# Router logits of a mixture of experts: the product over four column groups of TensorE, partial sums folded while the logits are turned

### What does this kernel compute?

```python
def hier_moe(x, w_group, b_group, w_router, b_router, w_gate, w_up, w_down):
    t = x.reshape(bsz * s, d)                                  # 512 x 1024
    g_prob = softmax((t @ w_group) + b_group, axis=-1)         # 4 group logits
    g_w, g_idx = lax.top_k(g_prob, 1)
    e_logits = ((t @ w_router) + b_router).reshape(n_tok, 4, 4)  # 16 expert logits
    e_logits = take_along_axis(e_logits, idx, axis=1)[:, 0]
    e_w, e_idx = lax.top_k(softmax(e_logits, axis=-1), 2)
    ...
    hid = silu(einsum('td,edf->tef', t, w_gate)) * einsum('td,edf->tef', t, w_up)
    hid = hid * combine[:, :, None]
    return einsum('tef,efd->td', hid, w_down).reshape(bsz, s, d)
```

### Which lines change?

The router weights are padded with zero columns from 20 to 32. K-tile k goes to column group k % 4, so that its result lies on PSUM partitions 32 * (k % 4) and the 31 after it; each group sums two k-tiles. ScalarE copies all 128 partitions. Instead of a transpose, an ordinary matmul with the copied partial sums as weights and the constant `fold` as the streamed operand turns the logits and adds the four groups. `fold` (128 x 20, four identity blocks one below the other) is made in setup by three additions on VectorE.

```diff
@@ setup, VectorE
                 dve.tensor_copy(neg_bf[:, :], C["neg_row"]).then_inc(vector.done, vector.step())
+                dve.tensor_tensor(fold[:, :], C["ident"][:, 0:NR], C["ident"][:, 32:32 + NR], ALU.add).then_inc(vector.done, vector.step())
+                for at in (64, 96):
+                    dve.wait_ge(vector.done, vector.n)
+                    dve.tensor_tensor(fold[:, :], fold[:, :], C["ident"][:, at:at + NR], ALU.add).then_inc(vector.done, vector.step())
@@ moe
-        w_rt = sb("w_rt", [P, KD, NR])
+        w_rt = sb("w_rt", [P, KD, 32])
@@ route_and_experts, TensorE
                 for k in range(KD):
-                    engine = (scalar, vector)[k % 2]
+                    engine, group = (scalar, vector)[k % 2], k % 4
                     pe.wait_ge(engine.done, engine.at(f"hT{k}"))
-                    m = mm(bank[0][0:NR, :], w_rt[:, k, :], h2T[:, k, :], k == 0, k == KD - 1)
+                    m = mm(bank[0][32 * group:32 * group + 32, :], w_rt[:, k, :], h2T[:, k, :], k < 4, k >= 4)
                 m.then_inc(tensor.done, tensor.step("logitsT"))
                 pe.wait_ge(scalar.done, scalar.at("logitsT"))
                 for i in range(NT):
-                    m = pe.transpose(bank[1][:, i * NR:(i + 1) * NR], logitsT[0:NR, i * P:(i + 1) * P], C["ident"][0:NR, 0:NR])
+                    m = mm(bank[1][:, i * NR:(i + 1) * NR], logitsT[:, i * P:(i + 1) * P], fold[:, :], True, True)
                 m.then_inc(tensor.done, tensor.step("logits"))
@@ route_and_experts, ScalarE
-                act.activation(logitsT[0:NR, :], bank[0][0:NR, :], ACT.Copy).then_inc(scalar.done, scalar.step("logitsT"))
+                act.activation(logitsT, bank[0][:, :], ACT.Copy).then_inc(scalar.done, scalar.step("logitsT"))
@@ layout, host
-"w_router": tiles(router),
+"w_router": tiles(np.concatenate([router, np.zeros((L, D, 32 - NR), np.float32)], -1)),
```

More of the change, by code:

```diff
@@ L172, in build @@
         order_bf = sb(top, "order_bf", [P, 2, P], BF16)
+        fold = sb(top, "fold", [P, NR])
         cos_t = sb(top, "cos_t", [P, T])
@@ L186, in pcol @@
             return par[:, PARAMS[name][0] + i:PARAMS[name][0] + i + 1]
-        setup(nc, A, known, seen, C, const, ident_bf, neg_bf, ccols, token_bf, order_bf, cos_t, sin_t, rows1, rows2, x_tm, h_tm, ms, eps)
+        setup(nc, A, known, seen, fold, C, const, ident_bf, neg_bf, ccols, token_bf, order_bf, cos_t, sin_t, rows1, rows2, x_tm, h_tm, ms, eps)
         for layer in range(L):
@@ L192, in build @@
                    arena, x_tm, h_tm, ms, eps)
-            moe(nc, A, known, seen, layer, bank, C, ccols, token_bf, order_bf, par, pcol, x_tm, h_tm, ms, eps)
+            moe(nc, A, known, seen, layer, bank, fold, C, ccols, token_bf, order_bf, par, pcol, x_tm, h_tm, ms, eps)
         NAMED[0] = ""
@@ L231, in normalise, with setup @@
         dve.scalar_tensor_tensor(out, x, ms[:, 2 * NT + i:2 * NT + i + 1], gain, ALU.mult, ALU.mult).then_inc(vector.done, vector.step(f"h{i}"))
-def setup(nc, A, known, seen, C, const, ident_bf, neg_bf, ccols, token_bf, order_bf, cos_t, sin_t, rows1, rows2, x_tm, h_tm, ms, eps):
+def setup(nc, A, known, seen, fold, C, const, ident_bf, neg_bf, ccols, token_bf, order_bf, cos_t, sin_t, rows1, rows2, x_tm, h_tm, ms, eps):
     with ExitStack() as ctx:
@@ L1110, in mixers, with moe @@
         record(seen, steps)
-def moe(nc, A, known, seen, layer, bank, C, ccols, token_bf, order_bf, par, pcol, x_tm, h_tm, ms, eps):
+def moe(nc, A, known, seen, layer, bank, fold, C, ccols, token_bf, order_bf, par, pcol, x_tm, h_tm, ms, eps):
     with ExitStack() as ctx:
@@ L1172, in route_and_experts @@
     match, idx1, rows_of, counts, weight = (B[n] for n in ("match", "idx1", "rows_of", "counts", "weight"))
-    cf, logitsT, either = B["cf"], B["logitsT"], B["either"]
+    cf, logitsT, either, fold = B["cf"], B["logitsT"], B["either"], B["fold"]
     rank = ccols[:, COLS["rank"][0]:COLS["rank"][0] + EG].rearrange("p (o e) -> p o e", o=1).to_broadcast([P, NT, EG])
@@ L1792, in layout @@
     arrays = {"x": a["x"].reshape(T, D), "positions": a["positions"], "const": const, "ccols": ccols, "params": par,
-              "ffn_gain": a["norm_ffn_g"].reshape(L, D), "w_router": tiles(router), "w_moe": np.concatenate([gu, dn], 1), "final_norm_g": a["final_norm_g"],
+              "ffn_gain": a["norm_ffn_g"].reshape(L, D), "w_router": tiles(np.concatenate([router, np.zeros((L, D, 32 - NR), np.float32)], -1)), "w_moe": np.concatenate([gu, dn], 1), "final_norm_g": a["final_norm_g"],
               "w_in": slots, "w_uq": tiles(uq), "w_ukv": ukv, "w_out": w_out}
```

### Where does the old version spend its time?

The page is one execution under the profiler, slowest core; times in us unless marked ns, Lnnn a source line. Parts: engine busy times, 40 slices in busy tenths (PEclk is TensorE's granted clock), DMA queues, the critical chain, the costliest instruction groups (busy, mean ns, idle before and its releaser), DMA issues. The chain is left out here.

```text
span 1178.4 us, 12046 instructions
## 1 busy us (share of the span) xinstructions
PE 1003.1 (85%) x4288; PEld 686.3 (58%) x4289; DVE 642.8 (55%) x941; ACT 519.2 (44%) x886; POOL 246.7 (21%) x188
## 2 busy tenths in 40 slices
PE   2999999997897599999179999999879849999960
PEld 2787676554463466676067866764536526776630
DVE  5784244445322677776469723455361256777736
ACT  5545333635212366564264443345451125555622
POOL 1553213305000111110244331231230010111001
PEclk9999999999898799999689999999999978999985
DMA  5436102200305899994562711211030188999925
GB/s 194 165 98 259 36 19 72 107 1 1 125 1 197 341 351 409 416 415 192 179 221 77 263 72 36 72 36 72 1 125 1 47 332 330 394 413 418 361 80 216
DMA packets 45662, 210.42 MB, mean 179 GB/s; under 512 B 4256, under 2 KB 8608, under 8 KB 29216
## 3 DMA queue, kind: packets, MB, share of 16 engines
q1 hardware_dynamic: 38688, 184.45, 40.4%
q0 software_dynamic: 6912, 25.17, 5.8%
HBM read 171.85 MB, written 37.75 MB: 178 GB/s over the span
## 5 line engine op out<-in xcount | busy, mean ns | idle before, releaser
L1484 DVE TENSOR_TENSOR gu_lo<-w_gu,gu_hi 128x2048 fp32r<-128x2048 f32 x64 | 146.5, 2291 | 88.3 <-ACT gu_hi L1356 88.3
L1081 POOL TENSOR_TENSOR w_lo<-ring,w_hi 128x512 fp32r<-128x512 f32 x104 | 138.6, 1341 | 259.4 <-ACT w_hi L671 259.2
L425 PE MATMUL bank<-hT_hi,w_hi 128*128 128x512 f32 x416 | 175.4, 422 | 10.5 <-ACT conv L671 5.5
L425 PE MATMUL bank<-hT_lo,w_hi 128*128 128x512 f32 x416 | 163.8, 394 | 0.0
L425 PE MATMUL bank<-hT_hi,w_lo 128*128 128x512 f32 x416 | 163.6, 393 | 0.0
L1356 ACT ACTIVATE gu_hi<-w_gu 128x2048 fp32r<-128x2048 f32 x64 | 122.3, 1913 | 75.7 <-PE bank L1253 75.7
L1253 PE MATMUL bank<-w_down,hidT 128*128 128x512 f32 x256 | 115.4, 593 | 1.5 <-ACT hidT L1381 1.5
L1253 PE MATMUL bank<-gu_hi,xT_hi 128*128 128x512 f32 x256 | 105.6, 412 | 6.4 <-DVE xT_lo L1489 6.4
L1244 POOL DMA_INDIRECT xe<-h,idx x32 | 41.8, 1306 | 295.4 <-DVE ye L1551 213.5
L1253 PE MATMUL bank<-gu_hi,xT_lo 128*128 128x512 f32 x256 | 102.3, 400 | 0.0
L1253 PE MATMUL bank<-gu_lo,xT_hi 128*128 128x512 f32 x256 | 101.9, 398 | 0.0
(11 more groups left out here) (242 smaller groups left out, 1655.8 us busy)
## 6 DMA issues: line engine op xcount, KB each, us to landing
w_gu<-in_w_moe SPq DMA_DIRECT2D x64, 1024.0 KB, 11.3
w_down<-in_w_moe SPq DMA_DIRECT2D x32, 1024.0 KB, 7.4
ring<-in_w_in SPq DMA_DIRECT2D x24, 1024.0 KB, 4.9
y<-ye SPq DMA_DIRECT2D x32, 512.0 KB, 6.3
y<-zeros SPq DMA_DIRECT2D x2, 5120.0 KB, 19.9
residual<-arena SPq DMA_DIRECT2D x2, 2048.0 KB, 11.8
ring<-in_w_out SPq DMA_DIRECT2D x4, 1024.0 KB, 4.8
arena<-residual SPq DMA_DIRECT2D x2, 2048.0 KB, 8.0
```

The lines of the kernel that those rows point to most:

```text
L425: return pe.matmul(out, lhsT, rhs, start=start, stop=stop, skip_group_check=True)
L1081: pool.tensor_tensor(w_lo[:, n % 2, HALF[part], :], ring[:, slot % 2, HALF[part], at:at + P], w_hi[:, n % 2, HALF[part], :].bitcast(F32), ...
L1484: tt(w_lo[:, part, :], w_gu[:, e % GU_AHEAD, part, :], w_hi[:, part, :].bitcast(F32), ALU.subtract).then_inc(vector.done, vector.step(f"w_ ...
```

### How long did it take before?

| | before |
|---|---|
| time, median of 3 runs | 1181.3 us (1179.66 to 1181.9) |
| profiled execution, its own time | 1180.15 us |
| span in the profile | 1178.4 us |
| PE (matmul) busy | 1003.1 us, 85% |
| DVE (VectorE) busy | 642.8 us, 55% |
| ACT (ScalarE) busy | 519.2 us, 44% |
| DMA, mean over the span | 179 GB/s |

### Faster or slower?

New time over old: 0.9964, so close to no change.

The changed kernel took 1176.5 us (median of 20 runs, 1172.8 to 1180.7), the kernel before 1180.9 us (median of 20, 1177.2 to 1185.4). The ratio is 0.9964, with a 95% interval of 0.9952 to 0.9975: 4.3 us less, between 3.0 and 5.7. The profiled execution of the changed kernel has a span of 1173.6 us against 1178.4, with PE busy for 993.3 us against 1003.1.

The account below looks back on a forecast made before the run. The prediction took one serial chain, from turned tiles through router product and gather to the first expert, to bound the kernel. 1181.3 - 4.8 (2.4 us a layer) + 0.4 (gather meeting the preload) = 1176.9 us, range 1172.4 to 1182.6.

Parts of the forecast that it names:

- the router chain is exposed, so what it loses the end loses: Serial chain from turned tiles to first expert: nothing hides it, so its loss shortens the kernel twice, once per layer.
- the passes overlap only in pairs, nine slots of 0.43 us, 3.0 us saved: Router product: next tile's first pass runs beside this tile's second; 16 slots become 9, 3.9 us against 6.9.
- turning the logits by a matmul that also adds the groups costs 0.6 us more per layer: Fold after the logits' copy: eight full 128x128 passes replace four single ones, 1.0 us against 0.42.
- ScalarE's copy of 128 partitions costs what that of 20 did: Copy of the logits: 0.59 us for 20 partitions, with the same 512 elements streamed for 128.
- the additions in setup hide behind the sines: Setup: three additions, about 0.6 us, fit in the 0.89 us in which VectorE waits for the sines.
- the gather only touches the preload's tail, 0.2 us a layer: Token gather, moved 2.4 us forward, only touches the tail of the first two experts' preloads; 0.2 us a layer taken off.
- the prediction's own case of four groups at once: Router product in four slots, 1.7 us, with the preload's tail eating about 1 us of that a layer: 1173 us.
- the expert stage follows unchanged: Expert stage after the gather: follows it unchanged, with no gain or loss of its own.
- The way to the other side: Router product: column groups do not overlap, 16 passes keep 6.9 us, only the longer fold is left: 1182.5 us.

### Why the prediction came out right, and which of its steps did not

The prediction was 1176.9 us, and the measured median 1176.5. Two of its terms were wrong by about 2 us per layer each, in opposite directions. That they cancelled was luck, and the close total says little for the mechanism that gave it.

**Main cause.** The router product ran its 16 passes in four column groups at once, and took 1.99 us from its first pass to the copy instead of 7.08, in each layer. Of the 5.1 us, 0.65 went to the longer turning of the logits, and 2.3 to 2.5 went to the first gather of tokens, whose data now wait until the preload of the first experts' weights has left the DMA engines. What is left is 1.93 and 2.13 us. With every k-tile in one column group the product was back at 7.09 us and the kernel took 1183.6 us, 2.5 more than before. With 3 MB of the preload moved behind the gather, the gather's wait fell from 6.7 to 7.0 us back to 4.2 to 4.5, as before the change, and the kernel took 1173.8 us, while the same move in the kernel before gave 1181.4 us and no gain.

**Step: the router chain is exposed, so what it loses the end loses.** Right, as far as the times can tell. The table has, for each kernel, the time from the start of the block of experts to the first pass of expert 0, both layers added, in one profiled execution, and beside it what the kernel's time did, in us against the kernel before:

| kernel | block start to expert 0 | change of it | change of the time |
|---|---|---|---|
| before | 63.11 | | |
| four column groups | 58.69 | -4.4 | -4.3 (-5.7 to -3.0) |
| two column groups | 59.46 | -3.7 | -2.6 (-4.3 to -0.9) |
| four groups, 3 MB of preload after the gather | 55.57 | -7.5 | -7.8 (-10.6 to -4.8) |
| before, 3 MB of preload after the gather | 63.21 | +0.1 | +1.8 (-0.1 to +3.8) |
| changed kernel, all in one group | 66.64 | +3.5 | +2.5 (+0.8 to +4.2) |

All five changes of the time agree with the change of the chain within their intervals, though the chain of a single execution scatters by a microsecond or so with the gather's wait.

**Step: the passes overlap only in pairs, nine slots of 0.43 us, 3.0 us saved.** Wrong. It assumed that the second pass of a k-tile, held by its own group, also holds the passes behind it. The product took four slots, and 5.1 us were saved. When neighbouring k-tiles were put in one group, where strict order would need 5.6 us, the 16 passes took 2.22. So a held pass is overtaken by passes of a free group. The page "TensorE: Matmul & The Clock Gate" of the Trainium skill, section "The mechanism", says of matmuls in different tiles of the array that they start and end in program order, "strict FIFO, no reordering". These traces do not agree: with each pass counted by that rule the product would have taken 3.9 us, and 5.6 us in the run with neighbours in one group, and it took 1.92 and 2.22. With the two passes counted as one matmul, the 1.92 us would fit, but the neighbours would take 4.3 us.

**Step: turning the logits by a matmul that also adds the groups costs 0.6 us more per layer.** Right: 1.10 against 0.46. It is eight passes, as the prediction counted from passes with 128x128 weights, and it stays 1.1 us with the weights on 64 or 32 partitions.

**Step: ScalarE's copy of 128 partitions costs what that of 20 did.** Right: 0.60 against 0.59 us.

**Step: the additions in setup hide behind the sines.** Right: VectorE's wait for the sines shrank from 0.89 to 0.37 us, and the operation after it started no later (18.07 against 18.18 us).

**Step: the gather only touches the preload's tail, 0.2 us a layer.** Wrong, for two reasons. The gather moved forward by 4.4 us and not by 2.4, as the product was shorter than thought. And the price of such a meeting was set too low: even the prediction's own case of four groups at once gave it 1 us, where 2.5 and 2.3 were measured. (That case was also added up wrongly: its terms give 1174.1 us, and not 1173.) The preload fills the DMA engines until 22.3 us after the start of the block. The gather is now issued 18.4 and 18.6 us after it and waits 6.70 and 6.96 us; issued at 23.5 and 22.8 us it waited 4.21 and 4.65. With two groups (issue at 20.2 and 21.5 us) it waited 5.42 and 4.38.

Most of the price is a hold: in the five layers with an issue between 18.4 and 20.3 us and the whole preload ahead of it, the gather's first packet started at 22.2 us, whenever it had been issued, and in the nine others 1.7 or 1.8 us after the issue. That makes 2.0 and 1.9 of the 2.5 and 2.3 us. In the rest the gather's own transfer took longer, beside the second gather, which had been issued meanwhile. Whether the gather is held by the whole preload or only by the load of 1 MB that is under way is open: by an estimate from the 418 GB/s of the windows, one such load takes 2.5 us, and the hold was 2.0.

The page "Trainium Kernel Development and Optimization" of the Trainium skill, section "Key Constraints", says that transfers issued from different engines' queues run on the same 16 DMA engines and interleave. That they share the engines, the traces show. That they interleave holds at one place and not at the other: at this meeting 210 packets of SyncE's preload ran in 3.7 us and none of GpSimd's gather, while in the kernel with two groups, from 8 us after the issue of its first gather, 99 packets of the one and 100 of the other ran in the same 3 us.

**Step: the expert stage follows unchanged.** Not tested well by one pair of traces, since that stage has two lengths (the last section). From the first expert pass to the gather of the results it took 173.59 and 175.90 us before, 175.84 and 175.80 after.

**The way to the other side.** The prediction named groups that do not overlap at all, with 1182.5 us. That is what the kernel does if all k-tiles sit in one group: 1183.6 us, 2.5 us more than before (0.8 to 4.2), where the prediction counted 1.2.

### What carries over to other kernels?

A product with few output columns, whose passes stand one behind the other on a chain that nothing hides, can be spread over the column groups: 7.1 us became 2.0, at the price of summing the groups, which cost 0.65 us where it went into a matmul that turned the result anyway. Before counting the gain, look at what the chain will meet when it comes earlier: here the preload had ended only 0.5 to 1.2 us before the gather was issued, and half of what was won ran into it. Moving loads that are not yet needed behind the gather was worth nothing before the change (1181.4 against 1180.9 us) and about 3 us after it (1173.8 against 1176.5).

### What did the runs show of the hardware that was not expected?

Passes overtake each other across column groups, even between the two passes of one float32 matmul: a float32 product of 16 passes in four groups runs in four slots of 0.43 us, whichever of the two orders its k-tiles are listed in (1.92 and 2.22 us).

A gather from GpSimd's queue, issued while about 1.7 MB of SyncE's plain loads were still to move, started its first packet 3.6 to 3.8 us after its issue (three layers), when those loads were all but done. With nothing left to move by then it took 1.7 or 1.8 us (nine layers).

The expert stage has two lengths, and the granted clock tells them apart. In all 14 layers of the seven profiled executions, TensorE stands idle twice between experts 0 and 1, for 0.8 to 1.0 us each, until VectorE has delivered. In ten layers the clock then fell from 2.4 to 1.2 GHz for about 3 us, and the stage took 175.3 to 175.9 us; in four it did not fall, and the stage took 173.5 to 173.7. The windows of the kernel with two groups show both, here its first layer (start of expert 0 at 393.53, stage 175.28 us):

```profile
399.53:402.53 3.00, 2.59 (x20) 2.17 (x18) 2.12 (x1) 2.96 (x4) 0.00 (x0) 1.00 1.01 429
402.53:405.53 3.00, 1.68 (x5) 1.25 (x6) 2.23 (x5) 2.71 (x4) 0.00 (x0) 0.82 1.00 423
405.53:408.53 3.00, 3.00 (x10) 2.29 (x9) 2.43 (x3) 0.00 (x0) 0.42 (x1) 0.61 1.00 423
```

The same kernel and windows, second layer (start of expert 0 at 967.73, stage 173.66 us):

```profile
973.73:976.73 3.00, 2.26 (x18) 1.91 (x16) 2.46 (x2) 2.96 (x5) 0.00 (x0) 1.00 1.00 422
976.73:979.73 3.00, 2.02 (x9) 1.52 (x10) 2.23 (x4) 2.37 (x3) 0.00 (x0) 1.00 1.01 429
979.73:982.73 3.00, 2.96 (x14) 2.11 (x13) 2.10 (x3) 1.52 (x1) 0.75 (x1) 1.00 1.02 431
```

The clock (the third number from the end) reads 0.82 and 0.61 in the one and 1.00 in the other, over the same two idle stretches. What tells the layers apart is when the clock had risen to 2.4 GHz: 3.0 to 3.3 us after the first pass of expert 0 in the four layers in which it then stayed, and 3.9 to 5.8 us after it in the ten in which it fell. The fall occurs with slow and fast products alike (three of six layers with a product of 7 us, seven of eight with a shorter one). Whether an earlier gather makes it likelier is left open: it would be a further cost of the change of up to 1 us or so per layer, and eight and six layers are too few to say.
